# Splitting the experts' gathered rows once: two fp32r products per block in place of one fp32 product

### What does this kernel compute?

```python
def moe_swiglu(h, w_router, w_gate, w_up, w_down):
    logits = xt @ w_router
    top_logit, top_idx = lax.top_k(logits, TOP_K)
    gates = jax.nn.softmax(top_logit, axis=-1).reshape(-1)
    ...
    def expert_block(args):
        tok, e = args
        xb = xt[tok]                       # the gather: 128 rows for expert e
        return (jax.nn.silu(xb @ w_gate[e]) * (xb @ w_up[e])) @ w_down[e]
    ...
    y = jax.ops.segment_sum(contrib, flat_tok, num_segments=n_tok)
```

### Which lines change?

`sel` becomes an fp32r tile at the same place. `hn` is split once, behind the router's products: ScalarE copies it to an fp32r high part and GpSimd subtracts to form the low part; the two parts take the place of `ht_h` and `ht_l`. The gather makes two fp32r products per block of 128 columns and 128 tokens, and the first gather also waits for the split.

```diff
+        sel = nc.alloc_sbuf_tensor_at("sel", [P, T, P], F32R, offset=arena_at + 4 * DK * P * 4)
+        hn_h = ht_h[:, :, :].rearrange("p (t k) c -> p t (k c)", t=T)
+        hn_l = ht_l[:, :, :].rearrange("p (t k) c -> p t (k c)", t=T)
...
-        _, sel, sel_g, sgt, m_silu, m_act, y_e = layout(
+        _, _, sel_g, sgt, m_silu, m_act, y_e = layout(
...
+                        cols = slice((half * 4 + k) * P, (half * 4 + k + 1) * P)
                         for t in range(T):
-                            last = mm(ps(use)[:, k * P:(k + 1) * P],
-                                      hn[:, t, (half * 4 + k) * P:(half * 4 + k + 1) * P], sel[:, t, :],
-                                      start=t == 0, stop=t == T - 1)
+                            mm(ps(use)[:, k * P:(k + 1) * P], hn_h[:, t, cols], sel[:, t, :], start=t == 0, stop=False)
+                            last = mm(ps(use)[:, k * P:(k + 1) * P], hn_l[:, t, cols], sel[:, t, :], start=False,
+                                      stop=t == T - 1)
...
             pe.wait_ge(sel_ready, 1)
+            pe.wait_ge(hn_split, 1)
             gather("gather0", 0)
...
             norm_banks(3)
+            act.wait_ge(*filled("router_rows"))
+            act.wait_ge(hn_ready, T * 4)
+            fn(hn_h, hn[:, :, :], ACT.Copy).then_inc(hn_high, 1)
             act.wait_ge(r_in, 1)
             fn(r_e, r_e, ACT.Exp).then_inc(r_exp, 1)
...
             load_gain(4, w["norm_final_g"])
+            pool.wait_ge(hn_high, 1)
+            nc.gpsimd.tensor_tensor(hn_l, hn[:, :, :], hn_h.bitcast(F32), ALU.subtract).then_inc(hn_split, 1)
```

More of the change, by code:

```diff
@@ L480, in build_trunk @@
         route_ready = sem("route_ready")
+        hn_high = sem("hn_high")
+        hn_split = sem("hn_split")
         sel_ready = sem("sel_ready")
```

### Where does the old version spend its time?

One profiled execution on the slowest core, in us unless ns is written; L12 is line 12 of the kernel. 1 busy time (PEld: TensorE's weight loads), 2 busy tenths in 40 slices (PEclk: granted clock), 3 DMA queues, 4 the chain that ended last, 5 costly groups with the idle time before them and its releaser, 6 DMA issues.

```text
span 1653.2 us, 21897 instructions
## 1 busy us (share of the span) xinstructions
PE 1579.6 (96%) x8253; PEld 1314.1 (79%) x8253; DVE 1196.2 (72%) x1008; ACT 1011.4 (61%) x853; POOL 24.0 (1%) x42
## 2 busy tenths in 40 slices
PE   4999999999899769999999999999999999999996
PEld 4976999998899658877877887887887887887885
DVE  3454544444757568888888888888887887887886
ACT  4333434433487347767767767767776776776774
POOL 1000000000011000000000000000000000000000
PEclk9999999999999889999999999999999999999999
DMA  9530555555443229989989998998998998998992
GB/s 304 167 103 26 191 181 189 191 179 153 149 145 107 73 104 356 365 300 367 368 313 345 362 334 326 355 367 297 354 379 288 357 376 282 361 378 282 359 381 86
DMA packets 214405, 438.01 MB, mean 265 GB/s; under 512 B 10106, under 2 KB 63440, under 8 KB 214352
## 3 DMA queue, kind: packets, MB, share of 16 engines
q1 hardware_dynamic: 213168, 433.77, 74.1%
q0 software_dynamic: 1184, 3.50, 0.7%
HBM read 436.20 MB, written 1.05 MB: 264 GB/s over the span
## 4 chain that ended last, share of the span: by engine, by line
PE 92%; DVE 3%; ACT 2%; issue 1%; DMA 1%; SPq 1%; DVEq 0%; POOL 0%; ACTq 0%
PE bank L671 27%; PE bank L673 27%; PE bank L672 27%; PE bank L1065 2%; PE bank L1102 2%; PE bank L1026 2%; DVE low L528 2%; ACT high L523 1%; PE bank L771 1%; PE bank L664 1%; DMA raw<-in_ev_w_in 1%; SPq L622 0%; DVE hn L1405 0%; PE bank L790 0%; PE bank L789 0%
## 5 line engine op out<-in xcount | busy, mean ns | idle before, releaser
L528 DVE TENSOR_TENSOR low<-raw,high 128x2048 fp32r<-128x2048 f32 x411 | 938.5, 2290 | 299.2 <-ACT high L523 298.2
L523 ACT ACTIVATE high<-raw 128x2048 fp32r<-128x2048 f32 x411 | 786.9, 1917 | 414.0 <-PE bank L673 409.4
L671 PE MATMUL bank<-high,xg_h 128*128 128x512 f32 x896 | 361.7, 404 | 4.5 <-DVE low L528 2.9
L673 PE MATMUL bank<-high,xg_l 128*128 128x512 f32 x896 | 354.3, 395 | 0.0
L672 PE MATMUL bank<-low,xg_h 128*128 128x512 f32 x896 | 354.3, 395 | 0.0
L671 PEld LDWEIGHTS bank<-high,xg_h 128*128 128x128 f32 x896 | 168.5, 188 | 49.1 <-DVE low L528 6.4
L673 PEld LDWEIGHTS bank<-high,xg_l 128*128 128x128 f32 x896 | 168.5, 188 | 40.5
L672 PEld LDWEIGHTS bank<-low,xg_h 128*128 128x128 f32 x896 | 168.7, 188 | 36.9
L671 PE MATMUL bank<-ht_h,high 128*128 128x256 f32 x672 | 192.7, 287 | 3.0 <-DVE vec L1469 3.0
L672 PE MATMUL bank<-ht_l,high 128*128 128x256 f32 x672 | 191.3, 285 | 0.0
L673 PE MATMUL bank<-ht_h,low 128*128 128x256 f32 x672 | 191.3, 285 | 0.0
(11 more groups left out here) (272 smaller groups left out, 1437.8 us busy)
## 6 DMA issues: line engine op xcount, KB each, us to landing
raw<-in_moe_w_gate SPq DMA_DIRECT2D x113, 1024.0 KB, 6.9
raw<-in_moe_w_up SPq DMA_DIRECT2D x112, 1024.0 KB, 6.9
raw<-in_moe_w_down SPq DMA_DIRECT2D x112, 1024.0 KB, 6.7
raw<-in_ffn_w_gate SPq DMA_DIRECT2D x14, 1024.0 KB, 5.0
raw<-in_ffn_w_up SPq DMA_DIRECT2D x14, 1024.0 KB, 5.0
raw<-in_ffn_w_down SPq DMA_DIRECT2D x14, 1024.0 KB, 4.9
raw<-in_od_w_in SPq DMA_DIRECT2D x14, 1024.0 KB, 5.4
raw<-in_ev_w_in SPq DMA_DIRECT2D x10, 1024.0 KB, 11.3
```

Source lines behind the costliest of these rows:

```text
L523: nc.scalar.activation(high[:, n % SPLITS, :], raw[:, n % RAW, :], ACT.Copy).then_inc(high_ready, 1)
L528: nc.vector.tensor_tensor(low[:, n % SPLITS, :], raw[:, n % RAW, :], high[:, n % SPLITS, :].bitcast(F32), ALU.subtract).then_inc(split_rea ...
L671: mm(out, l_high, r_high, start=start, stop=False)
L673: return mm(out, l_low, r_high, start=False, stop=stop)
```

### What were the times without the change?

| | value |
|---|---|
| time, median of 3 | 1655.51 us (1655.15 to 1655.69) |
| span of the profiled execution | 1653.2 us |
| mean granted TensorE clock | 0.984 |
| TensorE products (PE) busy | 1579.6 us, 96% |
| TensorE weight loads (PEld) busy | 1314.1 us, 79% |
| VectorE (DVE) busy | 1196.2 us, 72% |
| ScalarE (ACT) busy | 1011.4 us, 61% |
| GpSimd (POOL) busy | 24.0 us, 1% |
| chain of work that ended last, PE's share | 92% |

### Did it help?

About level: a run takes 0.29% more time than it did.

The changed kernel takes 1660.68 us (median of 6, 1659.45 to 1662.29), the kernel before beside it 1655.6 us: a ratio of 1.0029, 95% interval 1.0017 to 1.0041. It is slower by about 5 us.

What follows compares the result with a forecast made beforehand. The expert stage was taken as bound by TensorE, with the gather in its order. About nothing gained in the gathers, plus 0.5 us allowed for the split and crowded routing, gave 1656 us, range 1642 to 1664.

Steps and rivals of the forecast that it cites:

- The gather gains nothing: Each gather on TensorE: bound by weight loads, 32 x 0.11 = 3.5 us before and after; within 0.2% given 0.5.
- A slower end by fp32r products that need more than one pass at 128 columns: Gathers on TensorE: twice the time adds 8 x 3.5 us, about 1684 us; slower by over 0.2% given 0.25.
- A faster end by quicker loads of fp32r: Gathers on TensorE: halved, 8 x 1.7 us, about 1642 us; faster by over 0.2% given 0.25.
- The routing stretch: Before the first gather: ScalarE copy, GpSimd subtraction done near 598 us; 0.5 us allowed, including crowding VectorE's routing steps.

### Why was the prediction right, and which term was mis-sized?

The changed kernel took 1660.68 us where 1655.6 us was measured before, a ratio of 1.0029 (1.0017 to 1.0041). The forecast was 1656 us, range 1642 to 1664, with half of the chance on a time within 0.2% and a quarter on one slower than that. So the time lies in the range, but on the side that was given a quarter (its interval begins at 0.17%), and not by the way to a slower end that was named. The lower end of the range is the sum for quicker loads in the gather, which did not come; the upper end follows from no term, and that it covered this loss is luck.

The main cause is the low part's subtraction on GpSimd: for its 4.50 us it held one small addition of the routing on VectorE, which took 4.58 us in place of 0.22 us. The first gather therefore started 12.78 us behind the router's rows in place of 8.42 us: 4.36 us of the loss. Beside a kernel before that measured 1654.73 us, the changed kernel with the subtraction left out took 1655.5 us, a ratio of 1.0005 (0.9995 to 1.0015); with the split put in alone and the plain gather kept, it took 1658.55 us, 1.0024 (1.0015 to 1.0033). So taking the subtraction away takes the loss away, and putting the split in alone brings most of it.

*The gather gains nothing* was forecast because it was, and would stay, bound by its weight loads. The gain of nothing held: between two fixed marks around the second gather, the transposes ahead of it and a large product behind it, lie 4.25 us before and 4.25 us after. That the new gather is bound by its loads held too. When half of the products moved only 64 columns, they still came 0.11 us apart; when the others loaded weights of only 64 columns, they came 0.06 us apart. Two fp32r products load the same 2 x 128 weight columns as the two records of one plain product did, and they stream in about half the time (512 columns in 0.23 us against 0.45 us in a plain record), which is hidden behind the loads. That the gather before was bound by its loads is not shown: by the 0.45 us for 512 columns a plain record of 128 columns would stream in about 0.11 us, an estimate, as long as its load. The Trainium skill, "TensorE: Matmul & The Clock Gate", section "LDWEIGHTS (loading the stationary operand)", gives a load as its columns divided by 1.2, in ns; that makes an estimate of 107 ns and 53 ns here, and the trace, with about 0.11 and 0.06 us from start to start, roughly agrees.

*A slower end by fp32r products that need more than one pass at 128 columns*, which would have doubled the gather's 3.5 us, did not come: 32 of them took 3.6 us and not 7. *A faster end by quicker loads of fp32r*, which would have halved it, did not come either.

*The routing stretch* is the term that was mis-sized: "I allow 0.5 us for it and for crowding VectorE's small routing steps", where "it" is the split ahead of the first gather, ScalarE's copy and GpSimd's subtraction. The delay measured 4.36 us. The prediction compared the subtraction's end (near 598 us, in fact 596.94 us) with the gather's present start and found it just in time. That asks only when GpSimd ends, not what it holds meanwhile. The two engines did not share: the addition stood for the subtraction's whole length. The Trainium skill, "SBUF — State Buffer", section "Who interferes with whom", says that a VectorE instruction with two inputs in SBUF contends with a GpSimd instruction that reads SBUF, and calls such contention an exclusive lock. The held addition is of that form, and the trace agrees, with 4.58 us beside 4.50 us. The runs show the hold; what the two engines hold against each other, no run isolates. That an instruction with one such input would have run through is something that no run here shows. When VectorE made the same subtraction itself, it took 2.29 us, mostly inside a wait, and the first gather came only 0.60 us late; that kernel took 1657.08 us, 1.0017 (1.0006 to 1.0027), an interval that overlaps the changed kernel's, so it is the trace that parts them.

*A term was missing*: the clock. In the profiled executions, the stretch from the first gather to the second is 126.98 us after against 125.55 us before, 1.43 us more, since TensorE stayed at 1.2 GHz through the gather and the first large products. With 4.36 us and 0.19 us from ahead of the router's rows, which is chance between executions, this makes up the 6.0 us between the two profiled spans; the medians are 5.1 us apart. In the two kernels with the plain gather, the clock rose inside the first gather; in all four with fp32r products it rose only later. Three of these, which keep the full gather, took 0.5 to 1.4 us longer over that stretch than the kernel before. Why is open, and one profile of each does not settle it. Nor do the medians: the split with the plain gather lost 3.8 us, the whole change 5.1 us, but their intervals overlap.

### What carries over to other kernels?

Faster streaming of a product buys nothing where its load of new weights takes as long, as here with 128 moving columns and 128 weight columns at 0.11 us: find out which of the two sets the pace before splitting an operand. Moving elementwise work to an idle GpSimd is not free when VectorE is on the critical path at that moment; look at which VectorE instructions run beside it, and read a long record of a small one as a hold. The same work on VectorE inside one of its waits put the first gather back by 0.6 us, where GpSimd put it back by 4.4 us.

### What did the runs show of the hardware?

- A GpSimd subtraction of 128x2048 with both inputs in SBUF held a 128x64 VectorE addition with both inputs in SBUF for its whole 4.50 us (4.58 us in place of 0.22 us), in three kernels out of three that had it, and the hold shows as duration, not as idle time. VectorE does the same subtraction in 2.29 us.
- fp32r products with 128x128 weights come 0.11 us apart at full clock with 128 and with 64 moving columns alike; with 64 weight columns they come 0.06 us apart. With 512 moving columns, fp32r products come 0.23 us apart and plain fp32 records 0.45 us.
- The first gather, 32 such products behind a stretch in which TensorE had little to do, ran at a granted clock of 0.50 throughout in the changed kernel; the one with plain fp32 products came back to full clock before its end. One profile of each shows it, and the reason is open.
